# Expert pairs written out, a gather for two experts at a time, and small tensors in fewer packets

## The chip, the cores and the metric

The kernel runs on one core of a Trainium2 chip. The metric is the device time of one execution in microseconds (us). Engines: PE (TensorE, matmuls; PEld its weight loads), DVE (VectorE), ACT (ScalarE), POOL (GpSimd), SP (SyncE, which only issues DMAs). Each engine runs its own instruction stream, and they meet at counting semaphores. SBUF is on-chip memory of 128 partitions; PSUM is eight banks of 128 x 512 fp32 into which PE writes.

## The reference

A two-layer encoder on 256 tokens of width 1024: attention (four differential heads, four latent MLA heads), then a dense SwiGLU in layer 0 and a top-2-of-8 expert SwiGLU in layer 1. All weights are fp32 and most of the time goes to reading and multiplying them.

```python
for l in range(2):
    h = rmsnorm(x, norm_mix[l]); proj = h @ w_in[l]
    da_q, da_k, da_v, c_q, c_kv, k_rope = split(proj, (512, 512, 512, 256, 128, 32))
    # differential attention: softmax(q1 k1) - lam * softmax(q2 k2), rope on q and k
    lam = exp(sum(q1*k1)) - exp(sum(q2*k2)) + lambda_init       # learned 64-vectors
    o_da = rmsnorm(diff_attention(...), da_subln[l], 1e-5) * (1 - lambda_init)
    q  = rmsnorm(c_q,  mla_q_norm[l])  @ mla_w_uq[l]
    kv = rmsnorm(c_kv, mla_kv_norm[l]) @ mla_w_ukv[l]
    x = x + concat(o_da, softmax_attention(q, k, v)) @ w_out[l]
    h = rmsnorm(x, norm_ffn[l])
    if l == 0: x = x + (silu(h @ w_gate) * (h @ w_up)) @ w_down      # width 2816
    else:      # each token goes to 2 of 8 experts of width 3584
        for e in range(8): y += combine[:, e] * swiglu(h, w_gate[e], w_up[e], w_down[e])
return rmsnorm(x, norm_final)
```

## The kernel before, in words

**Weights.** Weights stream from HBM in tiles of 2 MB (`raw`, six slots in the expert stage, four units of 128x1024 each). For precision each unit is split: ACT writes `w_hi` (rounded to fp32r, L588, `high`), DVE writes `w_lo` = weight - `w_hi` (L904, `low`), in a ring of six units. The activations are split the same way. A product is three matmuls of 512 columns (L1376 to L1378): hi x lo operands in turn. PE frees a ring place with `unit_used`; ACT waits for that, DVE waits for ACT, PE waits for DVE, SP's loads wait for DVE.

**Experts.** Each expert has seven steps of 512 hidden columns; a step is a gate tile, an up tile and a down tile (in all 72 matmuls of 512 columns) and four transposes of the activation (`turn_act`, L1580). A mask matrix `pick` (128 tokens x 128 slots, one per token half) puts the tokens of an expert into slots: `gather(e)` (L1658) multiplies `h_hi` and `h_lo` by it, 32 matmuls of 128 columns, and ACT writes the four result banks to `g_hi`, `g_lo` (`gather_out`, L783). `turn_pick` transposes it, and `scatter` (L1734) sends the result back, which DVE adds to `x` (`add_out`, L1257). At the change of expert PE's order is: `turn_act` of the last step, `gather(e+1)`, `finish(e)` (last down tile), gate tile and up tile of e+1, `scatter(e)`, `turn_pick(e+1)`. ACT's is: two or three units of `high`, `gather_out`, four units, `y_out` (L790, waits for the last down unit), five units, silu. DVE's follows ACT's, with `choose` (writes `pick`, L1242) inside the second step.

**Loops.** PE loops over seven experts and writes out the eighth. ACT, DVE (L1318) and SP loop three times over a pair of experts and write out the last pair. The seven steps hold an inner hardware loop: two turns of two steps on ACT and DVE, five turns of one step on PE.

**Layer 0, start.** SP loads half of x, two norm tensors as rows, the first w_in tile in two halves, the second tile, then positions one element at a time, and broadcasts to 128 partitions the rope frequencies, four lambda vectors, and three gain rows (`latent_gain`, `sub_gain`), then w_uq and w_ukv. PE transposes the gain rows (L1586), then x (L1463). DVE's order is: w_lo of units 0 to 3, the norm, w_lo of units 4 and 5, the rope angles (L1136 to L1145), the lambda products (L1149 to L1151); then in `attention`: w_lo of 6 and 7, `tables` (ending in `neg_lam`, L1120), the rotation of k_pe, a wait for `small_loaded` >= 80 (five loads, w_ukv the last), `sub_scaled` (L988), and the normed `latent` (L993) that PE transposes (L1479). ACT's is alike: w_hi of 4 and 5, then sines and the exponentials of lambda (L734 to L737), then w_hi of 6 and 7.

**End.** `ending` adds the last scatter, sums squares, and writes four output pieces of 256 KB (L537).

Of the kernel before, what the change touches and what calls it, by code (L numbers as in the profile page):

```python
# [28 lines left out]
P = 128  # L29
D = 1024  # L30
S = 256
TOKS = S // P
KC = D // P
# [70 lines left out]

def gain_at(k, c):

    return (k % 2 * DEPTH + k // 2) * KC + c
# [65 lines left out]

def encoder(nc, x_in, positions, w_in, w_out, norm_mix, norm_ffn, lq1, lk1, lq2, lk2, da_subln, mla_q_norm, mla_w_uq,
# [5 lines left out]
    with ExitStack() as ctx:  # L180
# [20 lines left out]
        g_flat = [sb(f"g_{n}", [P, KC * P], F32R) for n in ("hi", "lo")]  # L201
        g_hi, g_lo = (a[:, :].rearrange("p (c s) -> p c s", c=KC) for a in g_flat)
        last_hi, last_lo = (a[:, :] for a in g_flat)
# [5 lines left out]
        oT_hi = [g_flat[0][:, :].rearrange("p (c t) -> p c t", c=KC // 2), aT_hi]  # L209
        oT_lo = [g_flat[1][:, :].rearrange("p (c t) -> p c t", c=KC // 2), aT_lo]  # L210
        gain = [sb(f"gain{i}", [P, D]) for i in range(2)]
        gain_cols = sb("gain_cols", [P, 2 * DEPTH * KC])
# [3 lines left out]
        gain_rows = gain[1][0:2 * DEPTH * KC, 2 * P:3 * P]  # L216
# [51 lines left out]
        junk = sb("junk", [P, Q_RANK])  # L268


        w_uq = sb("w_uq", [P, 2, ML_Q_COLS])
        w_ukv = sb("w_ukv", [P, KV_COLS])
        latent_gain = sb("latent_gain", [P, Q_RANK + KV_RANK])
        sub_gain = sb("sub_gain", [P, DA_V])
        sub_scaled = sb("sub_scaled", [P, DA_V])

        lam_vecs = view(arena[:, 0:4 * DEPTH * DA_DIM], "p (i l c) -> p i l c", i=4, l=DEPTH)
        lam_prod = view(arena[:, 512:512 + 2 * DEPTH * DA_DIM], "p (i l c) -> p i l c", i=2, l=DEPTH)
        angle = view(arena[:, 768:768 + TOKS * FREQS], "p (t c) -> p t c", t=TOKS)
        turns_f = view(arena[:, 896:896 + TOKS * FREQS], "p (t c) -> p t c", t=TOKS)  # L280
        lam_dots = sb("lam_dots", [P, 2, DEPTH])
        lam_exps = sb("lam_exps", [P, 2, DEPTH])
        neg_lam = sb("neg_lam", [P, DEPTH])
        pos_i = sb("pos_i", [P, TOKS], I32)
# [4 lines left out]
        cos_t = sb("cos_t", [P, TOKS, DA_DIM + ROPE])  # L289
        sin_t = sb("sin_t", [P, TOKS, DA_DIM + ROPE])  # L290
# [30 lines left out]
        pick = sb("pick", [P, TOKS, P], F32R)  # L321
        pickT = sb("pickT", [P, TOKS, P], F32R)
# [3 lines left out]
        bank = [psum[:, i, :] for i in range(8)]  # L326

# [7 lines left out]
        rope_in, lam_in = sem("rope_in"), sem("lam_in")  # L335
        gain_loaded = [sem(f"gain_loaded{i}") for i in range(2)]
# [69 lines left out]
        def _(sp):  # L406
# [17 lines left out]
            def load_rows(l):  # L424
                sp.dma_start(latent_gain[:, 0:Q_RANK], mla_q_norm[l:l + 1].to_broadcast([P, Q_RANK])).then_inc(small_loaded, 16)
                sp.dma_start(latent_gain[:, Q_RANK:], mla_kv_norm[l:l + 1].to_broadcast([P, KV_RANK])).then_inc(small_loaded, 16)
                sp.dma_start(sub_gain[:, :], da_subln[l:l + 1].to_broadcast([P, DA_V])).then_inc(small_loaded, 16)
# [1355 lines left out]
```

## Time and profile before

| what | value |
|---|---|
| median of 3 runs | 1437.46 us (1437.46 to 1438.53) |
| the profiled execution's own time | 1441.39 us |
| its span, first to last instruction | 1439.7 us |
| PE busy | 97% |
| DVE, ACT busy | 80%, 69% |
| HBM read | 415.84 MB, mean 290 GB/s |

The page of the profile gives the busy share of each engine. PE spans overlap (a matmul of 512 columns is shown with 0.39 us but the next starts 0.23 us later), so the costs below are taken from start to start. A row of the timeline that ends in [t <-who] says that the engine was idle t us and what ended it.

### The profile page before, as it was taken

To read this page: it belongs to the slowest core of one execution; us is meant where nothing else is said; L and a number is where in the kernel's file an instruction comes from. 1 tells how busy PE (TensorE), PEld (TensorE's weight loads), DVE (VectorE), ACT (ScalarE), POOL (GpSimd) and SP (SyncE) were. 2 spreads that over 40 slices of the span, in tenths; PEclk is the share of its full clock that TensorE was granted. 3 is DMA by queue.
4 is the path that set the end of the run, shared out by engine and by line. 5 is a ranking of instruction groups with operands and counts; after the bars stand their busy time and mean duration, and the time that the engine had idled before them with its cause. 6 is when DMAs were issued, how large, how long until landed. Compare 5 with 4: busy or idle time off the path is not lost.

```text
span 1439.7 us, 19740 instructions
## 1 busy us (share of the span) xinstructions
PE 1399.7 (97%) x6633; PEld 1163.9 (81%) x6633; DVE 1158.5 (80%) x1360; ACT 999.9 (69%) x1271; POOL 1.6 (0%) x13
## 2 busy tenths in 40 slices
PE   7999999999899999999999999999999999999997
PEld 6778888888688888888788888878888888888885
DVE  6784655467777988987998899789989979988996
ACT  6375444453757886887778688778878777777785
POOL 0000000000000000000000000000000000000000
PEclk9999999999999999999999999999999999999999
DMA  8415554374069997998899799889979989997970
GB/s 298 167 55 181 196 201 158 123 246 171 21 234 362 386 374 294 387 378 310 330 391 376 285 388 386 308 319 396 381 288 388 378 315 362 391 383 287 387 290 31
DMA packets 155382, 417.51 MB, mean 290 GB/s; under 512 B 5024, under 2 KB 10944, under 8 KB 147392
## 3 DMA queue, kind: packets, MB, share of 16 engines
q1 hardware_dynamic: 155184, 416.37, 77.4%
q10 hardware_dynamic: 144, 0.52, 0.1%
q8 instruction: 21, 0.34, 0.1%
q14 instruction: 33, 0.27, 0.1%
HBM read 415.84 MB, written 1.05 MB: 290 GB/s over the span
## 4 chain that ended last, share of the span: by engine, by line
PE 90%; DVE 4%; issue 2%; ACT 1%; SPq 1%; DMA 1%; DVEq 0%; ACTq 0%
PE psum L1376 27%; PE psum L1378 27%; PE psum L1377 27%; PE psum L1580 2%; PE psum L1658 2%; DVE w_lo L904 1%; DMA w_ukv<-in_mla_w_ukv 1%; PE psum L1542 1%; PE psum L1566 1%; PE psum L1634 1%; PE psum L1463 0%; SPq L421 0%; ACT arena L675 0%; DVE neg_max L1033 0%; PE psum L1734 0%
## 5 line engine op out<-in xcount | busy, mean ns | idle before, releaser
L904 DVE TENSOR_TENSOR w_lo<-raw,w_hi 128x1024 fp32r<-128x1024 f32 (+2 forms) x454 | 527.6, 1208 | 103.1 <-ACT w_hi L588 99.5
L588 ACT ACTIVATE w_hi<-raw 128x1024 fp32r<-128x1024 f32 (+2 forms) x454 | 462.3, 1048 | 128.4 <-PE psum L1378 123.3
L904 DVE TENSOR_TENSOR w_lo<-arena,w_hi 128x1024 fp32r<-128x1024 f32 x336 | 392.6, 1220 | 26.9 <-ACT w_hi L588 24.1
L588 ACT ACTIVATE w_hi<-arena 128x1024 fp32r<-128x1024 f32 x336 | 345.9, 1059 | 47.2 <-PE psum L1378 44.4
L1376 PE MATMUL psum<-w_hi,g_hi 128*128 128x512 f32 x928 | 367.6, 396 | 6.1 <-DVE w_lo L904 5.0
L1378 PE MATMUL psum<-w_hi,g_lo 128*128 128x512 f32 x928 | 362.2, 390 | 0.0
L1377 PE MATMUL psum<-w_lo,g_hi 128*128 128x512 f32 x928 | 361.4, 389 | 0.0
L1376 PE MATMUL psum<-w_hi,y_hi 128*128 128x512 f32 x568 | 222.0, 391 | 1.1 <-DVE y_lo L1104 1.1
L1378 PE MATMUL psum<-w_hi,y_lo 128*128 128x512 f32 x568 | 221.6, 390 | 0.0
L1377 PE MATMUL psum<-w_lo,y_hi 128*128 128x512 f32 x568 | 221.0, 389 | 0.0
L1376 PEld LDWEIGHTS psum<-w_hi,g_hi 128*128 128x128 f32 x928 | 175.3, 189 | 41.4 <-DVE w_lo L904 5.9
L1378 PEld LDWEIGHTS psum<-w_hi,g_lo 128*128 128x128 f32 x928 | 174.4, 188 | 37.3
L1377 PEld LDWEIGHTS psum<-w_lo,g_hi 128*128 128x128 f32 x928 | 174.8, 188 | 34.5
L1376 PEld LDWEIGHTS psum<-w_hi,y_hi 128*128 128x128 f32 x568 | 106.7, 188 | 23.0 <-DVE y_lo L1104 1.3
L1376 PE MATMUL psum<-w_hi,t_hi 128*128 128x512 f32 (+2 forms) x320 | 122.3, 382 | 2.8 <-DVE w_lo L904 2.7
L1378 PEld LDWEIGHTS psum<-w_hi,y_lo 128*128 128x128 f32 x568 | 106.6, 188 | 22.4
L1377 PEld LDWEIGHTS psum<-w_lo,y_hi 128*128 128x128 f32 x568 | 106.7, 188 | 21.8
L1378 PE MATMUL psum<-w_hi,t_lo 128*128 128x512 f32 (+2 forms) x320 | 120.6, 377 | 0.0
L1377 PE MATMUL psum<-w_lo,t_hi 128*128 128x512 f32 (+2 forms) x320 | 120.4, 376 | 0.0
L718 ACT ACTIVATE y_hi<-psum 128x512 fp32r<-128x512 f32 (+1 forms) x68 | 39.6, 591 | 88.7 <-PE psum L1580 88.7
L1104 DVE TENSOR_TENSOR y_lo<-psum,y_hi 128x512 fp32r<-128x512 f32 (+1 forms) x68 | 45.8, 681 | 44.4 <-ACT y_hi L718 40.8
L1376 PEld LDWEIGHTS psum<-w_hi,t_hi 128*128 128x128 f32 x320 | 60.6, 189 | 14.1 <-issue 2.6
(205 smaller groups left out, 909.4 us busy)
## 6 DMA issues: line engine op xcount, KB each, us to landing
raw<-in_moe_w_gate SPq DMA_DIRECT2D x28, 2048.0 KB, 9.7
raw<-in_moe_w_up SPq DMA_DIRECT2D x28, 2048.0 KB, 9.8
arena<-in_moe_w_up SPq DMA_DIRECT2D x28, 2048.0 KB, 9.5
arena<-in_moe_w_down SPq DMA_DIRECT2D x28, 2048.0 KB, 9.1
arena<-in_moe_w_gate SPq DMA_DIRECT2D x28, 2048.0 KB, 9.5
raw<-in_moe_w_down SPq DMA_DIRECT2D x28, 2048.0 KB, 9.4
raw<-in_w_in SPq DMA_DIRECT2D x6, 2048.0 KB, 13.8
raw<-in_ffn_w_gate SPq DMA_DIRECT2D x5, 2048.0 KB, 7.8
```

The costliest lines, as they stand in the source:

```text
L588: sc.activation(dst, src, ACT.Copy).then_inc(hi_ready, 1)
L718: sc.activation(aT_hi[:, 0:chunks, (at + t) * P:(at + t + 1) * P], bank[banks[t]][:, 0:chunks * P].rearrange("p (c t) -> p c t", c=chunks) ...
L904: ve.tensor_tensor(lo, src, hi, ALU.subtract).then_inc(lo_ready, 1)
L1104: ve.tensor_tensor(aT_lo[at], bank[banks[t]][:, 0:chunks * P].rearrange("p (c t) -> p c t", c=chunks), aT_hi[at].bitcast(F32), ALU.subtrac ...
L1376: pe.matmul(out_ap, a_hi, b_hi, start=first, stop=False)
L1377: pe.matmul(out_ap, a_hi, b_lo, start=False, stop=False)
L1378: return pe.matmul(out_ap, a_lo, b_hi, start=False, stop=last)
L1542: ins = pe.matmul(scores[j % 2][:, c, :], q, k, start=True, stop=True)
L1566: ins = pe.matmul(bank[6 + j % 2][:, c * P:(c + 1) * P], probsT[j % 2][:, c * S + kc * P:c * S + (kc + 1) * P], v, start=(kc == 0), stop=( ...
L1580: ins = pe.transpose(bank[banks[t]][:, c * P:(c + 1) * P], a[:, c, :], ident[:, :])
L1634: pe.matmul(bank[7][:, 0:P], ident[:, :], before[:, :], start=True, stop=True)
L1658: ins = pe.matmul(bank[GATHER_BANKS[g]][:, c * P:(c + 1) * P], src[:, t, k * P:(k + 1) * P], pick[:, t, :], start=(t == 0), stop=(t == TOK ...
```

## The change

1. **Experts.** PE, ACT, DVE and SP write out the three pairs in the first pass over the experts (the fallback pass for over-full experts, which does not run here, keeps its loops). PE's inner loop is four turns, and the last step has its `turn_act` between the second and third down unit, for all experts.
2. **Gather.** `pick` holds both experts of a pair side by side (256 columns), `g_hi`, `g_lo` are twice as large. One gather serves two experts: two parts of 16 matmuls of 256 columns, one part ahead of `finish`, one behind it. `choose` writes four pieces once in two experts.
3. **Start.** Both halves of x go by SP, the gain rows of five tensors by ACT's queue as rows; they are transposed together, and the gains of the latents and of the heads are folded into copies that exist anyway. Positions come as two rows and are transposed on PE; the lambda vectors come to one partition, and a matmul with ones spreads the result. `sub_scaled` and the broadcasts of gain rows are gone. Six fill matmuls run ahead of the first transpose.
4. **Order in layer 0.** w_hi and w_lo of units 4 and 5 come behind the sines and the lambda exponentials. `tables` waits for the spread lambda.
5. **Head norm** in two wide DVE operations for eight. **End:** two output pieces of 512 KB, both square roots ahead of the scaling.

```diff
-        gain_cols = sb("gain_cols", [P, 2 * DEPTH * KC])
+        gain_cols = sb("gain_cols", [P, 3 * P // KC])
...
-        pick = sb("pick", [P, TOKS, P], F32R)
+        pick = sb("pick", [P, TOKS, PAIR, P], F32R)
...
             def load_start():
-                sp.dma_start(pos_i[:, :], positions.rearrange("o (t p) -> p (o t)", p=P),
-                             allow_slow_non_contiguous=True).then_inc(rope_in, 16)
+                sp.dma_start(pos_i[:, :], positions.rearrange("o (t p) -> (o t) p", p=P)).then_inc(rope_in, 16)
                 sp.dma_start(freq[:, :], freqs.to_broadcast([P, FREQS])).then_inc(rope_in, 16)
...
-                    sp.dma_start(lam_vecs[:, i, :, :], vec.unsqueeze(0).to_broadcast([P, DEPTH, DA_DIM])).then_inc(lam_in, 16)
+                    sp.dma_start(lam_vecs[:, i, :, :], vec.unsqueeze(0)).then_inc(lam_in, 16)
...
                     if l == 0 and n == 0:
                         load_first()
+                        load_start()
...
-                    if l == 0 and n == 1:
-                        load_start()
-                        load_rows(0)
...
-                with sp.Fori(0, EXPERTS // PAIR - 1) as p:
-                    pair(p, p, True)
+                if unit0 == MOE_UNIT:
+                    for p in range(EXPERTS // PAIR - 1):
+                        pair(p, None, True)
... (ACT and DVE alike)
# ACT
+            for norm_w in (norm_mix, norm_ffn, mla_q_norm, mla_kv_norm, da_subln):
+                sc.dma_start(gain_rows[at:at + rows, :], ...).then_inc(gain_rows_loaded, 16)
...
             norm(0)
-            high(Place(0, 0), [4, 5])
             sc.wait_ge(angles, 1)
...
             sc.activation(lam_exps[:, :, :], lam_dots[:, :, :], ACT.Exp).then_inc(lam_exp, 1)
+            high(Place(0, 0), [4, 5])
             attention(0)
...
-                    gather_out(e + 1)
+                    if pair_no is not None:
+                        gather_out(pair_no, 0)
                     high(nxt, range(-1, 3))
+                    if pair_no is not None:
+                        gather_out(pair_no, 1)
                     y_out(nxt)
# DVE
-                ve.wait_ge(small_loaded, 80 * (l + 1))
-                ve.tensor_scalar(sub_scaled[:, :], sub_gain[:, :], 1.0 - lambda_init(l), None, ALU.mult)
...
-                            for hd in range(DA_HEADS):
-                                ... scalar_tensor_tensor(out=o, in0=o, scalar=o_r[...], in1=sub_scaled[:, :], ...)
+                            ve.tensor_tensor(o, o, o_r[:, t, :].unsqueeze(2).to_broadcast([P, DA_HEADS, P]),
+                                             ALU.mult).then_inc(h_ready, 1)
...
-                ve.wait_ge(lam_exp, 1)
-                chain(ve.tensor_tensor(neg_lam[:, :], lam_exps[:, 1, :], lam_exps[:, 0, :], ALU.subtract))
+                ve.wait_ge(lam_spread, 1)
...
+            ve.wait_ge(rope_in, 32)
+            ve.tensor_copy(pos_row[:, :], pos_i[:, :]).then_inc(pos_ready, 1)
             turn_x(0, 1)
             low(Place(0, 0), range(1, 4), REST)
             norm(0)
-            low(Place(0, 0), [4, 5])
...
+            ve.wait_ge(lam_exp, 1)
+            ve.tensor_tensor(lam_diff[:, :], lam_exps[:, 1, :], lam_exps[:, 0, :], ALU.subtract).then_inc(lam_ready, 1)
+            low(Place(0, 0), [4, 5])
             attention(0)
# PE
                 columns(place, 4, of_h, TOKS, (2, 3), FB)
+                if l == 0:
+                    pe.wait_ge(lam_ready, 1)
+                    pe.matmul(bank[7][:, 2 * P:2 * P + DEPTH], ones[0:1, :], lam_diff[:, :], ...).then_inc(lam_spread, 1)
                 pe.wait_ge(lat_ready, l + 1)
...
-                        for c in range(4):
-                            k = 4 * (g // 2) + c
+                        if part:
+                            pe.wait_ge(g_ready, p * 8 + (e0 * 4 + g + 1))
+                        for c in range(2):
+                            k = part * 4 + g // 2 * 2 + c
                             for t in range(TOKS):
-                                ins = pe.matmul(bank[...][:, c * P:(c + 1) * P], src[...], pick[:, t, :], ...)
+                                ins = pe.matmul(bank[...][:, c * S:(c + 1) * S], src[...], pick[:, t, :, :]..., ...)
...
+                        if n < PAIR - 1:
+                            finish(e, tail)
+                            gate(n + 1, nxt)
+                        elif more:
+                            gather(p + 1, 0)
+                            finish(e, tail)
+                            gather(p + 1, 1)
+                            gate(0, nxt, p * 8 + (8 + e0 * 4))
```

## Rows read from the trace of the kernel before

**Rows 1.** The page, busy time of PE (share of the span, instructions):
```profile
PE 1399.7 (97%) x6633; PEld 1163.9 (81%) x6633; DVE 1158.5 (80%) x1360; ACT 999.9 (69%) x1271; POOL 1.6 (0%) x13
```

**Rows 2.** The page, chain that ended last, shares by engine:
```profile
PE 90%; DVE 4%; issue 2%; ACT 1%; SPq 1%; DMA 1%; DVEq 0%; ACTq 0%
```

**Rows 3.** Windows, from gather to gather; columns: PE, PEld, DVE, ACT, POOL, clock, DMA:
```profile
549.49:673.01 123.52, 123.52 (x576) 103.25 (x576) 110.52 (x106) 96.17 (x105) 0.00 (x0) 1.00 0.95 357
673.01:800.24 127.23, 125.40 (x576) 104.40 (x576) 110.64 (x106) 96.64 (x105) 0.00 (x0) 0.99 0.93 347
...
923.76:1050.76 127.00, 123.81 (x576) 103.18 (x576) 110.34 (x106) 96.42 (x105) 0.00 (x0) 1.00 0.91 346
```

**Rows 4.** The chain in order of time (start, length, what), expert stage and one attention row:
```profile
81.80 0.86 PE psum L1542 x4
...
549.49 3.52 PE psum L1658 x32
...
696.59 3.02 issue
...
947.34 4.38 issue
```

**Rows 5.** The same chain around the first of these, in a narrow window:
```profile
699.61 0.06 DVEq L1318
```

**Rows 6.** Timeline of PE (start, length, engine, line, operation), 22 matmuls apart:
```profile
504.99 0.39 PE L1376 MATMUL psum<-w_hi,g_hi 128*128 128x512 f32 x1
...
509.98 0.39 PE L1377 MATMUL psum<-w_lo,y_hi 128*128 128x512 f32 x1
```

**Rows 7.** Timelines of PE, ACT and DVE at the change to the eighth expert:
```profile
1301.16 0.45 PE L1376 MATMUL psum<-w_hi,y_hi 128*128 128x512 f32 x1
...
1306.90 1.09 ACT L790 ACTIVATE y_hi<-psum 128x512 fp32r<-128x512 f32 x2 [1.15 <-PE psum L1378]
1307.88 4.85 ACT L588 ACTIVATE w_hi<-arena 128x1024 fp32r<-128x1024 f32 x5
...
1308.97 8.04 DVE L904 TENSOR_TENSOR w_lo<-arena,w_hi 128x1024 fp32r<-128x1024 f32 x7
```

**Rows 8.** Timeline of DVE ahead of the first gather:
```profile
432.37 0.60 DVE L1242 TENSOR_SCALAR pick<-slot_no,rank,mask 128x128 fp32r<-128x128 f32 x2
```

**Rows 9.** Timelines of SP and PE at the start:
```profile
6.22 3.02 SPq L432 DMA_DIRECT2D freq<-in_rope_freqs  x1
6.42 3.51 PE L1463 MATMUL psum<-ident,x 128*128 128x128 f32 x16
```

**Rows 10.** Timeline of DVE, layer 0, second and third tile:
```profile
20.80 0.16 DVE L1136 CAST pos_f<-pos_i 128x2 f32<-128x2 int32 x1
...
30.09 0.16 DVE L1120 TENSOR_TENSOR neg_lam<-lam_exps 128x2 f32<-128x2 f32 x1
...
33.32 0.23 DVE L988 TENSOR_SCALAR sub_scaled<-sub_gain 128x128 f32<-128x128 f32 x1 [1.03 <-DMA w_ukv<-in_mla_w_ukv]
...
33.67 1.41 DVE L993 SCALAR_TENSOR_TENSOR arena<-arena,lat_r,latent_gain 128x256 f32<-128x256 f32 x4
```

**Rows 11.** Timeline of ACT in the same stretch:
```profile
24.93 1.99 ACT L588 ACTIVATE w_hi<-raw 128x1024 fp32r<-128x1024 f32 x2
```

**Rows 12.** Timeline of PE in the same stretch:
```profile
27.28 0.50 PE L1376 MATMUL psum<-w_hi,t_hi 128*128 128x512 f32 x1 [0.64 <-DVE w_lo L904]
...
36.27 0.50 PE L1376 MATMUL psum<-w_hi,t_hi 128*128 128x512 f32 x1 [0.26 <-DVE w_lo L904]
...
37.60 0.63 PE L1377 MATMUL psum<-w_lo,t_hi 128*128 128x512 f32 x1
38.03 0.63 PE L1378 MATMUL psum<-w_hi,t_lo 128*128 128x512 f32 x1
```

**Rows 13.** Timeline of DVE, head norm of layer 1:
```profile
390.57 2.19 DVE L1055 SCALAR_TENSOR_TENSOR arena<-arena,o_r,sub_scaled 128x128 f32<-128x128 f32 x8
```

**Rows 14.** Timeline of SP at the end:
```profile
1434.33 2.27 SPq L537 DMA_DIRECT2D out_x<-arena  x4
```

More of the change, by code:

```diff
@@ L171, in at, with _dyn @@
         return ExpertPlace(unit, tile, e, fb)
+class MatmulPlace(Place):
+    def at(self, unit, tile, e=None, fb=None):
+        return MatmulPlace(unit, tile, e, fb)
+    def _dyn(self, n, per_expert, per_step):
+        for reg, per in ((self.e, PAIR * per_expert), (self.fb, per_step)):
+            if reg is not None:
+                n = reg * per + n
+        return n
 def encoder(nc, x_in, positions, w_in, w_out, norm_mix, norm_ffn, lq1, lk1, lq2, lk2, da_subln, mla_q_norm, mla_w_uq,
@@ L1427, in down_parts, with down @@
                 pe.sem_inc(unit_used, 1)
-            def down(place, i0, toks, banks, chunks, first, last, between=None):
+            def down(place, i0, toks, banks, chunks, first, last, between=None, at=0):
                 for c in range(chunks):
@@ L1471, in attention @@
                 turn_x(2 * l, 1)
-                columns(place, 0, of_h, TOKS, (0, 1), REST, x_since=2 * l)
+                columns(place, 0, of_h, TOKS, (0, 1), REST, x_since=2 * l, between=(1, turn_positions) if l == 0 else None)
                 columns(place, 4, of_h, TOKS, (2, 3), FB)
+                if l == 0:
+                    pe.wait_ge(lam_ready, 1)
+                    pe.matmul(bank[7][:, 2 * P:2 * P + DEPTH], ones[0:1, :], lam_diff[:, :], start=True, stop=True).then_inc(lam_spread, 1)
                 pe.wait_ge(lat_ready, l + 1)
@@ L1581, in turn_act, with keep_running @@
                     ins.then_inc(act_turned, 1)
+            def keep_running(n):
+                for _ in range(n):
+                    pe.matmul(bank[7][:, 0:P], ident[:, :], before[:, :], start=True, stop=True)
             pe.wait_ge(consts, CONSTS)
-            pe.wait_ge(gain_rows_loaded, 16 * 2)
-            n = 2 * DEPTH * KC
+            keep_running(6)
+            pe.wait_ge(gain_rows_loaded, 16 * 5)
+            n = GAIN_ROWS
             pe.transpose(bank[7][:, 0:n], gain_rows[:, :], ident[0:n, 0:n]).then_inc(gains_turned, 1)
@@ L1629, in _ @@
             ins.then_inc(routed_ps, 1)
-            def keep_running(n):
-                for _ in range(n):
-                    pe.matmul(bank[7][:, 0:P], ident[:, :], before[:, :], start=True, stop=True)
             keep_running(18)
@@ L1691, in steps @@
                         pe.wait_ge(aT_lo_ready, e * STEPS + i + (tok0 + 2))
-                        down(step, 8, 1, (5, 6), FB // P, False, False)
+                        down(step, 8, 1, (5, 6), FB // P, False, False, between=between)
+                    with pe.Fori(0, STEPS - 3) as i:
+                        step_of(step.plus(STEP_UNITS, STEP_TILES).turn(i), i, None)
                         turn_act(e * STEPS + i + (fb0 + 3), 1, (2,), FB // P)
-                    step = Place(step.unit, step.tile, e=reg)
@@ new lines, in experts @@
+                first = MatmulPlace(unit0, tile0)
+                gather(0, 0)
+                gather(0, 1)
+                gate(0, first, e0 * 4)
+                columns(first, 4, of_g(0), 1, (1,), FB)
+                if e0 == 0:
+                    pe.wait_ge(flag_ready, 1)
+                turn_pick(0)
+                if e0 == 0:
+                    for p in range(EXPERTS // PAIR - 1):
+                        pair(p, first.plus(p * PAIR * EXPERT_UNITS, p * PAIR * EXPERT_TILES), True)
+                else:
+                    with pe.Fori(0, EXPERTS // PAIR - 1) as p:
+                        pair(p, MatmulPlace(unit0, tile0, e=p), True)
```

295 lines of the change are left out of this document (165 added, 130 removed).

## The prediction

> **What bounds the kernel now.** I read the page first: PE is busy 97% of the span [rows 1], and the chain that ended last runs through PE for 90% [rows 2]. So an edit pays only where it takes PE's own work away or ends a moment in which PE starves; DVE at 80% and ACT at 69% matter only where they hand over late. Next I cut the expert stage, 988 us of the 1439.7, into windows that run from gather to gather [rows 3]. The window of the second expert shows PE busy 123.52 of 123.52 us: no idle time at all. Two windows are longer, 127.23 and 127.00 us, the ones behind the change to the third and to the fifth expert. The remaining four whole windows (the fourth, sixth, seventh and eighth experts) repeat 123.52. Then I asked the chain in order of time what lies in the two long ones: 3.02 and 4.38 us of "issue" [rows 4], and right behind the first a sequencer step of DVE on L1318 [rows 5], the head of DVE's loop over pairs. ACT, DVE and SP go round that loop twice; the last pair stands behind it in straight code, and its windows have no such gap. So DVE pays for a jump back over two experts of code. Last I walked through the first 40 us, where PE starves most, on three timelines [rows 9 to 12].
>
> **The gather.** Before, one gather is 32 matmuls of 128 columns in 3.52 us on the chain [rows 4], 0.110 us each, eight times: 28.3 us with a slightly longer first. After, one gather of 32 matmuls of 256 columns serves two experts: four times 32. No row shows a 256-column matmul of this type. Below: it can't well be cheaper than the 128-column one, 0.110. Above: the plain fp32 matmul of 256 columns in attention takes 0.86 / 4 = 0.215 [rows 4]. Between: 512 columns of the same fp32r type go at (509.98 - 504.99) / 22 = 0.227 [rows 6], or 0.113 for half of it. The weight products are of the gather's type and not of attention's, so I take 0.120 (0.113 and some fixed cost). After: 4 x 32 x 0.120 = 15.4 us. Term: **-12.9 us** (bounds -14.2 at 0.110 and -0.8 at 0.215).
>
> The Trainium skill (TensorE: Matmul & The Clock Gate, section LDWEIGHTS) puts a weight load at columns / 1.2 ns, 107 ns for 128, which would explain why 128 columns cost 0.110 here and not a quarter of 0.227. With its back-to-back formula (N/2.4 + 2.5 ns, 109 ns for 256) the term would be -14.3 us.
>
> **Does PE arrive too early once the gather is gone?** At the change inside a pair PE skips 3.5 us. The tight spot of a change is the fourth gate unit: at the eighth expert `finish` begins at 1301.16 and PE reaches the gate at 1301.16 + 24 x 0.227 = 1306.6, its fourth unit at 1306.6 + 18 x 0.227 = 1310.7. ACT starts `y_out` at 1306.90 and the next units at 1307.88; DVE's unit follows, 1308.97 to about 1310.1 (seven in 8.04) [rows 7]. Lead 0.6 us. But this chain starts from the end of `finish`, not from the gather, so at a change without gather all of it moves along and the lead stays. The last step's transposes sit between down units, which leaves 12 matmuls, 2.7 us, to hide the two evacuations of 0.6 and 0.7 us. Cost nothing; if that cover failed, 1.3 us at each change.
>
> At a change between pairs, part two of the gather (1.9 us) stands between `finish` and the gate, and ACT has to evacuate its four banks before `y_out`. The last bank can be read 1.9 us behind `finish`, so `y_out` starts 2.25 us later than now against PE's 1.9: the lead shrinks from 0.6 to about 0.25 us. Cost 0; bound 0.5 us, three times. `choose` is four operations in place of two once per pair, inside a step where DVE has slack; only at the very first gather PE waits for it: two pieces more at 0.60 / 2 [rows 8], **+0.5 us**.
>
> **Loops written out.** The two long windows fall to the length of the others: 3.71 + 3.48 = **-7.2 us** [rows 3]. Next late after that is nothing: in the straight last pair the same change runs at 123.52. The Trainium skill (Runtime: NRT & Kernel Launch, section Instruction fetch mechanics) says that a taken branch whose target lies outside the two-block window must fetch it first; the 3.02 us behind the jump [rows 4, 5] agree. The same sentence speaks against the change too, see the third rival.
>
> **The start.** Fill matmuls may let the transposes of x go faster than 3.51 / 16 = 0.22 us [rows 9], which would bring forward the first t_hi by some 0.8 us. Against it: two small gain copies, and DVE now waits behind w_lo of unit 0 for positions and frequencies, which queue behind 2.7 MB of x and w_in (in the trace the frequencies are issued at 6.22 [rows 9]). Net **+0.2 us**, bounds -1.0 and +1.0.
>
> **Layer 0, second tile.** Here I expect a loss. DVE's angles started at 20.80, behind w_lo of units 4 and 5 [rows 10]; now these follow the sines, a table load and the exponential, all of it 3.1 us earlier than before (20.80 less 17.7, the end of the norm). In the trace the first unit behind that sequence (ACT's from 24.93 [rows 11]) lets PE start at 27.28 [rows 12]. So PE can start the second tile at 27.3 - 3.1 = 24.2 us, where before it started at 21.0. Units 4 to 7 then follow without a gap: 48 matmuls at 0.227, end at 35.1 instead of 32.9.
>
> **Layer 0, third tile.** Before, DVE did `neg_lam` at 30.09, then tables and k_pe until 32.3, and stood until 33.32 for w_ukv [rows 10]; PE was idle from 32.9 to 35.1 and started the third tile at 36.27 [rows 12]. That wait goes. But DVE now waits in `tables` for the lambda matmul, which PE issues only behind its second tile, at 35.1. What follows on DVE is serial: 2.2 us from 30.09 to 32.3, 1.6 us from the reciprocal to the end of `latent` (1.41 in the row), less some 0.5 for cheaper forms: `latent` ready at 35.1 + 3.3 = 38.4, w_lo of unit 8 at 39.6, third tile at 39.8. Loss 39.8 - 36.3 = **+3.5 us**. Two idle stretches of over 3 us also give PE's clock occasion to fall: before, behind 2.2 us of idle time, seven matmuls took 0.43 us each [rows 12], 1.4 us in all, near the lower of its two levels (1.2 and 2.4 GHz). I add **+1.0 us**. Bounds of the two together: +1 to +8. Queued behind the waiting DVE are w_lo of units 8 to 11 and the rotation of q; SP's loads of the later tiles wait for them, with 13 us of PE work ahead.
>
> **Head norm.** Eight operations in 2.19 us [rows 13] become two of 512 columns, 1.3 us; the chain runs through them: 2 x -0.85 = **-1.7 us** (0 to -2). **End.** Square roots first bring the last half forward by 0.4 us; SP spends 2.27 us on four issues [rows 14], and two of them go, but the last piece is twice as large: **-0.6 us** (-1 to +0.3). Small loads of layer 1 and fewer broadcasts: PE doesn't wait for them; nothing, and if some wait shows, 1 us.
>
> **Sum**, against the profiled execution: -12.9 + 0.5 - 7.2 + 0.2 + 3.5 + 1.0 - 1.7 - 0.6 = -17.2 us; span 1439.7 to 1422.5, its own time 1441.4 to 1424.2. That execution is 3.9 us above the median of the runs, so the median goes from 1437.5 to 1420.3.
>
> **Rivals.**
> 1. *Layer 0 loses nothing.* If ACT and DVE get through their new order in time (lambda loaded early, few packets), the 4.5 us of loss vanish and some of the old idle time of 2.2 us too: 1410 to 1416, middle 1414. For it: w_ukv was the last to land. Against it: the order of DVE's stream is fixed, and `neg_lam` needs a matmul behind 48 others. Chance 0.13.
> 2. *256 columns at the fp32 rate.* 0.215 a matmul [rows 4], the gather saves 0.8 in place of 12.9: 1432. Against it: 512 columns of the same type at 0.227 [rows 6]. Chance 0.06.
> 3. *Slower: the inner loops' jumps stall as well.* Written out, DVE has eight copies of its inner loop instead of four, each at another place against the blocks in which code arrives, and each jumps back once. If a jump back has to fetch, DVE stands 3 to 4.4 us [rows 4], and PE lost 3.6 a time in the long windows [rows 3]. All eight: +28.8, 1449. It decides against the change from five of the eight (17.2 / 3.6 = 4.8). Against it: the windows of 123.52 hold such jumps and no idle time. Five or more: chance 0.03. One to three: mostly 1424 to 1431, chance 0.12. The skill's page named above has the same rule.
> 4. My forecast, 1416 to 1424: chance 0.66.
>
> **How the numbers follow.** Forecast 1420. The range takes the forecast's bounds, most of rival 1 and half of the mild form of rival 3: 1412 to 1428. A measurement of this kernel can tell some 0.2%, 3 us, from no change. Faster by more: 0.66 + 0.13 + 0.06 + 0.12 less a little = 0.96; same 0.01; slower 0.03.
>
> **What would show it.** Windows from gather to gather alternate, about 120 us inside a pair and 124 across, with none at 127; L1658's successor has 64 matmuls of each source and starts 0.12 us apart; no "issue" of 3 us on DVE. PE idle some 3 us before the second tile of layer 0 and again before the latent's transposes, and the third tile at 39 to 42 us. Wrong would be: a gather pitch of 0.2, PE waits on w_lo at the fourth gate unit, or a new issue gap inside an expert.

## The result and the profile after

| | before | after |
|---|---|---|
| median of 9 runs | 1440.40 us (1437.46 to 1443.94) | 1432.14 us (1429.84 to 1433.90) |
| profiled execution: own time, span | 1441.39, 1439.7 us | 1429.84, 1428.0 us |

The ratio is 0.9942, 95% interval 0.993 to 0.9954: 8.3 us less. The forecast was 17.2 us less, 1420 us with a range from 1412 to 1428. The direction holds, the size doesn't, and the time lies outside the range.

The page of the changed kernel, with its span, busy times and the chain's shares by engine, where [rows 1, 2] stood:

```profile
span 1428.0 us, 18457 instructions
PE 1390.2 (97%) x6520; PEld 1153.7 (81%) x6520; DVE 1156.5 (81%) x1349; ACT 998.1 (70%) x1273; POOL 1.6 (0%) x13
PE 93%; DVE 3%; ACT 2%; issue 1%; DMA 0%; ACTq 0%; DVEq 0%
```

Busy PE time fell by 9.5 us, and the chain's issue share went from 2% to 1%. The windows run here from an expert's first gate product to the next one's (columns as in [rows 3]: window, length, busy time and count of PE, PEld, DVE, ACT and POOL, the granted clock, DMA share, GB/s):

```profile
562.74:686.65 123.91, 123.91 (x576) 103.50 (x575) 111.05 (x108) 97.33 (x108) 0.00 (x0) 1.00 0.95 357
686.65:806.91 120.26, 120.26 (x545) 99.63 (x543) 110.02 (x104) 94.73 (x103) 0.00 (x0) 1.00 0.97 366
806.91:930.77 123.86, 123.86 (x576) 103.52 (x575) 111.05 (x108) 97.29 (x108) 0.00 (x0) 1.00 0.95 357
```

120 and 124 us in turn, PE never idle, no window of 127: the expert stage does what the forecast said. From the first gate product to the last product it takes 971.31 us and took 990.68, so 19.4 us less. The timeline of PE shows one part of a gather, where [rows 4] had 32 matmuls in 3.52 us:

```profile
677.35 0.64 PE L1734 MATMUL psum<-pick,t_hi 128*128 128x256 f32 x4
...
679.27 0.40 PE L1436 MATMUL psum<-w_hi,y_hi 128*128 128x512 f32 x1
```

16 matmuls in 1.92 us: 0.120 each, as taken. So the loss is elsewhere. The timeline of PE from the start to the third tile, which answers to [rows 9, 12]:

```profile
7.47 0.25 PE L1665 MATMUL psum<-ident,gain 40*128 40x40 f32 x1 [2.25 <-DMA gain<-in_da_subln]
7.66 1.97 PE L1526 MATMUL psum<-ident,x 128*128 128x128 f32 x16
12.27 0.44 PE L1436 MATMUL psum<-w_hi,t_hi 128*128 128x416 f32 x1 [2.64 <-DVE w_lo L946]
...
25.32 0.50 PE L1436 MATMUL psum<-w_hi,t_hi 128*128 128x512 f32 x1 [1.87 <-DVE w_lo L946]
...
26.48 0.63 PE L1437 MATMUL psum<-w_lo,t_hi 128*128 128x512 f32 x1
26.91 0.63 PE L1438 MATMUL psum<-w_hi,t_lo 128*128 128x512 f32 x1
...
38.04 0.38 PE L1544 MATMUL psum<-lam_diff,ones 1*128 1x2 f32 x2
41.84 0.66 PE L1550 MATMUL psum<-ident,arena 128*128 128x128 f32 x4 [3.42 <-DVE arena L1038]
...
42.97 0.57 PE L1436 MATMUL psum<-w_hi,t_hi 128*128 128x512 f32 x1 [0.26 <-DVE w_lo L946]
```

The second tile starts at 25.32 us (before 21.0), the third at 42.97 (before 36.27). A tile is 48 matmuls. Behind each of the waits of 2.64, 1.87 and 3.42 us some ten of them go at nearly twice their pitch: 26.48 to 26.91 is 0.43 us for 512 columns, and 0.227 is the rule. DVE, in the same stretch:

```profile
18.85 0.16 DVE L1183 COPY pos_f<-psum 128x2 f32<-128x2 f32 x1 [0.38 <-PE psum L1533]
...
38.53 0.23 DVE L1163 TENSOR_SCALAR neg_lam<-psum 128x1 f32<-128x1 f32 x2 [8.16 <-PE psum L1544]
...
40.77 1.01 DVE L1038 TENSOR_SCALAR arena<-arena,lat_r 128x256 f32<-128x256 f32 x4
41.70 4.63 DVE L946 TENSOR_TENSOR w_lo<-raw,w_hi 128x1024 fp32r<-128x1024 f32 x4
```

DVE stands 8.16 us for a matmul queued behind the whole second tile. The first row is a smaller wait of the same kind: DVE's norm is done, and the positions, which PE transposes in the middle of the first tile, come 0.38 us later. A wait that the forecast didn't have is at the first gather. The chain in order of time (start, duration, what; ACTq is ACT's sequencer) is:

```profile
440.81 0.17 DVE over_i L1283
...
441.00 0.49 ACTq L916
...
441.80 0.61 ACT g_hi L816
...
442.54 2.14 PE psum L1734 x16
```

L916 is ACT's load of the flag that chooses the fallback pass. DVE writes the flag behind `pick`, and ACT's first gather_out stands behind the load, so the second part of the first gather starts 1.0 us late.

In the two profiled executions the time went so (spans):

| stretch | before | after | change | forecast |
|---|---|---|---|---|
| to the third tile of layer 0 | 36.27 | 42.97 | +6.7 | +4.7 |
| to the first gather | 396.76 | 396.42 | -0.3 | -1.2 |
| first gather | 3.62 | 5.13 | +1.5 | +0.3 |
| expert stage | 990.68 | 971.31 | -19.4 | -20.4 |
| last product to end | 12.34 | 12.16 | -0.2 | -0.6 |
| span | 1439.7 | 1428.0 | -11.7 | -17.2 |

### The profile page after: what moved, and what is told of

Same layout as the page of the kernel before. It is cut to its first block, busy times and chain, and to the rows that moved or that the text cites. A ratio compares the mean times of both kernels' runs of the same rounds, so it can differ in the third digit from the quotient of the medians.

```text
span 1428.0 us, 18457 instructions
## 1 busy us (share of the span) xinstructions
PE 1390.2 (97%) x6520; PEld 1153.7 (81%) x6520; DVE 1156.5 (81%) x1349; ACT 998.1 (70%) x1273; POOL 1.6 (0%) x13
## 4 chain that ended last, share of the span: by engine, by line
PE 93%; DVE 3%; ACT 2%; issue 1%; DMA 0%; ACTq 0%; DVEq 0%
PE psum L1436 29%; PE psum L1438 29%; PE psum L1437 28%; PE psum L1653 2%; PE psum L1734 1%; PE psum L1639 1%; PE psum L1615 1%; DVE w_lo L946 1%; PE psum L1803 0%; PE psum L1802 0%; PE psum L1526 0%; ACT arena L702 0%; DVE neg_max L1077 0%; PE psum L1572 0%; PE psum L1562 0%
## 5 line engine op out<-in xcount | busy, mean ns | idle before, releaser
L1438 PE MATMUL psum<-w_hi,g_lo 128*128 128x512 f32 x896 | 349.6, 390 | 0.0
L1438 PEld LDWEIGHTS psum<-w_hi,g_lo 128*128 128x128 f32 x896 | 168.2, 188 | 36.2
L1438 PEld LDWEIGHTS psum<-w_hi,t_lo 128*128 128x128 f32 x320 | 61.6, 193 | 10.5
```

The costliest lines, as they stand in the source:

```text
L1438: return pe.matmul(out_ap, a_lo, b_hi, start=False, stop=last)
```

## Experiments

Three groups: the gaps of layer 0, the two gains of the expert stage, and the small terms with the clock. Ratios are to the kernel before, timed on the same chip in the same rounds; the changed kernel stands at 0.994.

**The changed kernel again.** No edit.

> The changed kernel itself, run again beside the next three, as their measure, and for a second profile of it. In its first nine runs spans went from 1428.0 us at a mean granted clock of 0.992 to 1432.1 us at 0.989, and the profiled one was the shortest. Theory (its spread is the clock, which falls in other of the gaps of layer 0 from run to run): median 1431 to 1433 us, ratio 0.993 to 0.995; the second profile has the same waits within 0.3 us, and any difference in span lies in stretches with a granted clock under 1. Rival (the spread is in the waits, for loads that land late): the waits differ by over 1 us between the two profiles.

Measured: 1431.71 us, ratio 0.994 (0.9925 to 0.9954), span 1429.9. The tiles start at 12.27, 25.19 and 42.83 us, within 0.15 us of the first profile; the expert stage takes 971.33. One wait differs: ahead of the first gather PE stands 1.19 us for `pick`, and 0.31 in the first profile. The rest is the clock. Windows over the first 60 us of the changed kernel, of this run with two later stretches, and of the run with both edits below (granted clock third from the end):

```profile
0.00:60.00 60.00, 47.27 (x198) 39.18 (x199) 36.43 (x93) 28.56 (x50) 1.60 (x13) 0.91 0.64 235
```
```profile
0.00:60.00 60.00, 48.15 (x199) 39.95 (x200) 36.48 (x94) 28.77 (x50) 1.59 (x13) 0.89 0.65 235
60.00:110.00 50.00, 46.14 (x262) 35.36 (x261) 37.15 (x89) 35.34 (x101) 0.00 (x0) 0.97 0.14 45
...
320.00:400.00 80.00, 76.24 (x400) 60.78 (x399) 56.68 (x130) 46.67 (x125) 0.00 (x0) 0.98 0.28 103
```
```profile
0.00:60.00 60.00, 53.77 (x236) 45.48 (x237) 42.57 (x105) 31.26 (x52) 1.60 (x13) 1.00 0.70 252
```

60 us at 0.91 and 0.89 are 5.4 and 6.6 us of missing clock; the same window of the kernel before has 0.97, 1.8 us. But the first 60 us don't make the 1.9 us between the two spans, since all three tiles start no later here. The difference comes up later: this run has 0.97 and 0.98 in the attention of the two layers (60 to 110 and 320 to 400 us), and the first profile has 1.00 in both. So apart from the wait for `pick`, which is over the 0.3 us allowed, the spread lies in the clock, as the theory said, but not at the tiles. One limit of this number: at the start it can read 1.00 while the matmuls are slow. In the third run 16 transposes take 3.7 us (2.0 in the changed kernel's first profile), and nine matmuls of the first tile go at 0.35 us for 0.19.

**The lambda matmul early.**

```diff
-                columns(place, 4, of_h, TOKS, (2, 3), FB)
-                if l == 0:
-                    pe.wait_ge(lam_ready, 1)
-                    pe.matmul(bank[7][:, 2 * P:2 * P + DEPTH], ...).then_inc(lam_spread, 1)
+                columns(place, 4, of_h, TOKS, (2, 3), FB, between=(0, spread_lam) if l == 0 else None)
```

> Changed kernel, with the matmul that spreads lambda moved from behind the second tile of layer 0 to behind its first unit (PE at about 27 us); the waits are the same. Theory (the third tile is late because DVE stands in the tables behind a matmul queued behind 48 others, 8.16 us in the trace of the changed kernel): DVE goes on at about 30.4 us, latent is ready at about 34 us, and the third tile starts at 38.5 to 39.5 us and not at 42.97; its first matmuls lose the slow clock too. Span and time fall by 4 to 5.5 us. Rival (DVE and ACT are behind in any case, since units 4 and 5 come late and w_lo of units 6 to 8 follow one another): the third tile starts at 42 us or later, the time falls by less than 1 us.

Measured: 1425.39 us, ratio 0.9896 (0.9879 to 0.9912). DVE no longer stands (first fence), and PE goes from the second tile straight into the third (second):

```profile
30.03 0.26 DVE L1160 TENSOR_SCALAR cos_t<-cos_t 128x192 f32<-128x192 f32 x1
30.32 0.23 DVE L1163 TENSOR_SCALAR neg_lam<-psum 128x1 f32<-128x1 f32 x2
```
```profile
38.40 0.60 PE L1552 MATMUL psum<-ident,arena 128*128 128x128 f32 x4
...
38.98 0.48 PE L1436 MATMUL psum<-w_hi,t_hi 128*128 128x512 f32 x1
```

The place of that one matmul cost 4.0 us at the third tile and 6.3 us in the time, somewhat more than the 4 to 5.5 expected. The rival, that DVE and ACT are late in any case, falls.

**Units 4 and 5 first.** `high(..., [4, 5])` and `low(..., [4, 5])` stand behind `norm(0)` again.

> Changed kernel, with w_hi and w_lo of units 4 and 5 back right behind the norm, ahead of sines and lambda exponentials, as in the kernel before. Theory (the order of the units costs only the gap ahead of the second tile): the second tile starts at 23.3 to 23.6 us, right behind the first, and not at 25.32; the clock doesn't fall there; the lambda matmul still stands behind the second tile, which ends at about 34.5 us (38.0 in the changed kernel); DVE reaches its wait before, so the third tile starts 5 us behind that end, at about 39 to 40. Time falls by 3 to 4 us. Rival (what is gained at the second tile is lost again at the third, since the lambda products come later by the time of two units, 1.6 us each on DVE): the third tile stays at 42 to 43 us, time within 1 us of the changed kernel.

Measured: 1428.25 us, ratio 0.9907 (0.989 to 0.9923). Second tile at 22.64 us, third at 39.10; PE still stands 3.4 us ahead of the latent's transposes. The gain of 3.5 us is within what was expected; the rival (all lost again at the third tile) falls.

**Both.** The lambda matmul is here behind the second unit.

> Changed kernel, with both edits: units 4 and 5 first, and the lambda matmul behind the second unit of the second tile. Theory (two separate gaps, order and place of the lambda matmul): second tile at 23.3 to 23.6 us, third tile right behind its end, at 35.5 to 36.5 us; time falls by 6.5 to 7.5 us, to a ratio of about 0.989 to the kernel before. Rival (the start of attention is bound by DVE's serial work, so that only one of the two gains can be had): third tile at 38.5 us or later, time falls by 4 us.

Measured: 1422.25 us, ratio 0.9867 (0.985 to 0.9883).

```profile
23.87 0.35 PE L1438 MATMUL psum<-w_hi,t_lo 128*128 128x416 f32 x1
24.06 0.39 PE L1436 MATMUL psum<-w_hi,t_hi 128*128 128x512 f32 x1
...
35.53 0.60 PE L1552 MATMUL psum<-ident,arena 128*128 128x128 f32 x4
...
36.10 0.48 PE L1436 MATMUL psum<-w_hi,t_hi 128*128 128x512 f32 x1
```

Both gaps are gone, the third tile is at 36.10, and neither the second nor the third tile has a slow matmul. The median fell by 9.5 us and not by 7: 6.9 us at the third tile, and the slow matmuls at the head of the third tile (some 1.6 us) went as well. The last 1 us has no place shown.

**Both, and the flag early.** ACT's `wait_ge(flag_ready, 1)` and `value_load` stand ahead of the last pair of experts.

> Changed kernel, with units 4 and 5 first, the lambda matmul behind the second unit of the second tile, and ACT's wait for the flag and its load of it moved ahead of the last pair of experts. Theory (in the changed kernel ACT reads the flag ahead of the first gather_out, 0.49 us at 441.0 us, and PE stands 1.04 us between the two parts of the first gather): the first gather takes 4.1 us and not 5.13, beside the 7 us in layer 0; time falls by 7.5 to 8.5 us, ratio to the kernel before about 0.988. Rival (PE stands there because four banks have to be read by ACT in any case): the first gather stays at 5.1 us, and the time is that of the run with the first two edits alone.

Measured: 1422.01 us, ratio 0.9867 (0.9851 to 0.9884).

```profile
431.03 0.74 PE L1739 MATMUL psum<-pick,t_hi 128*128 128x256 f32 x4 [0.32 <-DVE pick L1296]
...
434.96 0.40 PE L1439 MATMUL psum<-w_hi,g_hi 128*128 128x512 f32 x1
```

3.93 us in place of 5.13, without the gap: its cause is shown. 1.2 us can't be told in the medians, but this span, 1418.6 us, is the shortest of all profiled ones.

**Loops back.** The three pairs as a loop again on all four engines.

> Changed kernel, with the three pairs as a loop again on PE, ACT, DVE and SP; all else stays. Theory (the two gaps of 3 us behind the change to the third and fifth expert are the price of the jump back over two experts of code): they come back, 3 to 4 us each, and the time rises by 7.2 us (6 to 8.5). Rival (the larger gather buffer and the other order at the change have hidden the gaps in any case): under 2 us.

Measured: 1441.04 us, ratio 1.0002 (0.999 to 1.0014), 9.3 us above the changed kernel and a little outside the 6 to 8.5 expected. The two windows:

```profile
686.92:810.37 123.45, 120.45 (x544) 99.55 (x543) 110.02 (x104) 94.91 (x103) 0.00 (x0) 1.00 0.94 356
...
934.23:1059.14 124.91, 121.96 (x545) 100.65 (x543) 110.31 (x104) 95.09 (x103) 0.00 (x0) 0.99 0.94 352
```

They are 3.2 and 4.7 us longer than their likes; the second holds seven slow matmuls (1.5 us) behind the idle time. Sum 7.9, forecast 7.2.

**Only DVE written out, in the kernel before.** The other engines keep their loops.

> The kernel before, with the three pairs written out on DVE alone; PE, ACT and SP keep their loops. Theory (the two stretches of 3 us of issue behind the change to the third and fifth expert are DVE's jump back): both go, and the time falls by 7.2 us as in the forecast (6 to 8). Rival (ACT's or SP's jump ends as late as DVE's, which is only the last of them in the chain): one of them takes DVE's place and the time falls by under 2 us; in between, the gap that is left is that of the next engine.

Measured: 1434.74 us, ratio 0.9964 (0.9948 to 0.9981), 5.8 us less where 6 to 8 were expected; the interval holds both. All windows but the first are alike, two of them:

```profile
681.99:805.51 123.52, 123.52 (x575) 103.26 (x574) 110.52 (x107) 96.19 (x105) 0.00 (x0) 1.00 0.94 357
...
929.03:1052.55 123.52, 123.52 (x575) 103.25 (x574) 110.52 (x107) 96.19 (x105) 0.00 (x0) 1.00 0.95 357
```

The expert stage takes 983.49 us and took 990.68: the 7.2 us are DVE's jump alone, and no jump of PE, ACT or SP takes its place. The reading of [rows 5] is shown, as far as it names DVE's loop. Why the jump costs so much (the fetch of code, or the loop's own registers and addresses) these runs don't separate.

**The gather in 128 columns.** Each matmul of 256 columns becomes two.

> Changed kernel, with each gather matmul of 256 columns made into two of 128 columns (one for each expert of the pair), so 64 in place of 32 for a pair; buffers, order and waits stay. Theory (a matmul of this type costs 0.111 us at 128 and 0.120 us at 256 columns): each part of a gather takes 3.5 us and not 1.91, the time rises by 4 x (64 x 0.111 - 32 x 0.120) = 13.1 us. Rival (the gain from the gather came from the better place of its halves and not from the width): under 5 us.

Measured: 1445.14 us, ratio 1.0043 (1.0027 to 1.0058), 13.4 us above the changed kernel; the profiled span is 8 to 10 us above those of the changed kernel. The timeline and one window:

```profile
677.85 1.00 PE L1735 MATMUL psum<-pick,t_hi 128*128 128x128 f32 x8
```
```profile
563.24:690.44 127.20, 127.20 (x607) 106.79 (x606) 111.03 (x108) 98.17 (x108) 0.00 (x0) 1.00 0.94 353
```

The window is 3.3 us longer than 123.91, for 32 more matmuls: (3.3 + 32 x 0.120) / 64 = 0.111 each. The gain is the width's. The windows carry this, more than the medians do: the eight runs spread from 1439.93 to 1451.29 us at granted clocks of 0.994 to 0.985, so that 13.4 comes so near to the 13.1 expected is partly luck.

**No fill.** Without `keep_running(6)`.

> Changed kernel, without the six fill matmuls ahead of the first transposes. Theory (they warm PE for the transposes of x, 16 in 1.97 us against 3.51 before, and set off nothing else): the transposes take 3.5 us again, the first product starts about 1 us later (13.2 us), and the slow clock inside the first tile (12.85 to 15.9 us) stays: time +1 us. Rival (the early activity is what leads to the slow clock in the first tile): the first tile runs at full clock, its end is 0.5 to 1.5 us earlier than 23.3 us, time -1 us.

Measured: 1432.24 us, ratio 0.9947 (0.9932 to 0.9962), the same.

```profile
7.63 3.67 PE L1526 MATMUL psum<-ident,x 128*128 128x128 f32 x16
12.90 0.43 PE L1436 MATMUL psum<-w_hi,t_hi 128*128 128x416 f32 x1 [1.60 <-DVE w_lo L946]
```

The transposes are slow and the first product comes 0.6 us later. But this isn't shown to be the missing fill: with the same fill the 16 transposes took 1.97 us in the changed kernel's first profile, 2.89 in its second and 3.64 in the run with units 4 and 5 first. The first half of the first tile (24 matmuls) then runs at full clock (5.21 us for 6.39), as the rival said, but that isn't the missing fill's doing either: the run with units 4 and 5 first takes 5.19. And neither matters here, since the second tile waits for w_lo until 25.49 anyway.

**Small parts back.** Head norm in eight operations, the end with four pieces.

> Changed kernel, with the head norm in eight operations of 128 columns again in place of two of 512 (the second factor is a tensor of ones), and the end in the old form: four output pieces of 256 KB, each root ahead of its scaling. Theory by the two traces (PE's stretch to the output projection fell by 0.44 and 0.40 us, the end by 0.2 us): time +1.0 us. Forecast's own terms (1.7 for the head norm and 0.6 for the end): +2.3 us, 0.85 in each layer.

Measured: 1434.06 us, ratio 0.9959 (0.9944 to 0.9973): +2.4 with an uncertainty as large. The grouped rows of DVE for one layer, in this kernel and in the changed one:

```profile
L1099 DVE SCALAR_TENSOR_TENSOR arena<-arena,o_r,ones 128x128 f32<-128x128 f32 x8 | 2.2, 348 | 0.0
```
```profile
L1098 DVE TENSOR_TENSOR arena<-arena,o_r 128x512 f32<-128x512 f32 x2 | 1.3, 688 | 0.0
```

DVE pays 0.9 us less, but PE only 0.5: here its transposes start with the first half of the heads (wait of 0.39 us for L1099), and then wait 0.66 us for `g_hi`; in the changed kernel they run through and wait 0.91 there. By the stretches it is 0.51 us a layer and 0.2 to 0.4 at the end, 1.2 to 1.4 in all. The median alone would fit the forecast's 2.3 as well; it is the stretches that decide.

**x ahead of the gain rows**, on top of the three edits.

```diff
-            pe.wait_ge(gain_rows_loaded, 16 * 5)
-            pe.transpose(bank[7][:, 0:n], gain_rows[:, :], ...).then_inc(gains_turned, 1)
             attention(0)
...
                     turn_x(0, 0)
+                    pe.wait_ge(gain_rows_loaded, 16 * 5)
+                    pe.transpose(bank[7][:, 0:GAIN_ROWS], gain_rows[:, :], ...).then_inc(gains_turned, 1)
```

> Changed kernel, with the three edits of the combined run (units 4 and 5 first, lambda matmul behind the second unit of the second tile, flag read ahead of the last pair), and the transpose of the gain rows moved behind the first half of x's transposes. Theory (at the start PE stands 2.5 us for the last of five gain rows, with x already there): x is turned from 5.5 us on, the first product starts at 12.0 to 12.4 us and not at 12.98, and the time is 0.5 to 1.3 us below the combined run, near 0.986 of the kernel before. Rival (x lands no earlier than the gain row, or ACT's w_hi of unit 0 waits for w_in in any case): first product at 12.9 us, time the same.

Measured: 1421.34 us, ratio 0.9868 (0.9851 to 0.9885).

```profile
5.00 1.91 PE L1529 MATMUL psum<-ident,x 128*128 128x128 f32 x8
...
11.62 0.69 PE L1439 MATMUL psum<-w_hi,t_hi 128*128 128x416 f32 x1 [3.09 <-DVE w_lo L949]
```

The first product comes at 11.62 us, 1.36 earlier. But PE idles 3.09 us ahead of it, the first half of the first tile takes 7.32 us for 6.64, and at the third tile 0.7 us are left (35.60 for 36.29). The time is the same within the error; a gain of 0.5 to 1.3 us was expected.

**Fill in the two gaps.** `keep_running(14)` ahead of the second tile and `keep_running(26)` behind the lambda matmul, in the changed kernel.

> Changed kernel, with 14 matmuls of 128 columns into an unused bank between the first and the second tile of layer 0 and 26 behind the matmul that spreads lambda: they fill the two waits of 2.0 and 3.5 us with PE work, and nothing waits for them. Theory (the slow clock at the head of the second and third tiles follows from PE's idle time just ahead): the second tile starts at 25.3 as before but has no matmuls of 0.43 us, the third tile starts about 1.5 us earlier (41.5), and both tiles together end about 3 us earlier than in the changed kernel; time -3 us. Rival (the clock falls with the total load, or for idle time before that): the slow matmuls stay, time within 0.5 us.

Measured: 1431.47 us, ratio 0.9941 (0.9923 to 0.996), the same.

```profile
23.93 3.29 PE L1533 MATMUL psum<-before,ident 128*128 128x128 f32 x28
26.97 0.48 PE L1436 MATMUL psum<-w_hi,t_hi 128*128 128x512 f32 x1
...
38.36 6.07 PE L1533 MATMUL psum<-before,ident 128*128 128x128 f32 x52
...
44.84 0.48 PE L1436 MATMUL psum<-w_hi,t_hi 128*128 128x512 f32 x1
```

Both heads run at full clock: the third tile's first 24 matmuls take 5.5 us and not 7.16. But one call is two records, and the fill took 3.0 and 6.1 us, so the tiles start 1.7 and 1.9 us later and the gain is spent.

**The fill at the right size.** 8 and 14 calls.

> Changed kernel with the fill of the run before last (between the first and second tile of layer 0, and behind the matmul that spreads lambda) at the right size: one call of the fill turned out to be two matmul records of 0.109 us, so 28 and 52 of them took 3.0 and 6.1 us, longer than the waits of 2.0 and 3.5 us. Now 8 and 14 calls, 1.7 and 3.1 us. Theory (the slow heads of the tiles come from the idle time ahead, 10 and 9 matmuls with some 1.5 us lost each): the second tile starts at 25.3, the third at 41.5, both without slow matmuls; the fourth at 47.0 us where the changed kernel has 50.1; time -3 us, 1428.5. Rival (the clock given back here falls elsewhere): the head of the tiles is fast, but a later stretch loses as much, time within 1 us of 1431.7.

Measured: 1429.46 us, ratio 0.9928 (0.9916 to 0.994).

```profile
23.48 1.95 PE L1533 MATMUL psum<-before,ident 128*128 128x128 f32 x16
25.51 0.50 PE L1436 MATMUL psum<-w_hi,t_hi 128*128 128x512 f32 x1
...
41.59 0.50 PE L1436 MATMUL psum<-w_hi,t_hi 128*128 128x512 f32 x1 [0.26 <-DVE w_lo L946]
```

Neither head has a slow matmul, and the second half of the third tile starts at 47.16 us (50.13 and 49.91 in the two profiles of the changed kernel). The median is 2.3 us lower, but the intervals of the two ratios overlap; the rows decide. So idle time just ahead costs the clock, some 1.5 us a time, and filler takes that part back, but not the wait itself: the two edits that end the waits bring four times as much.

**The same for the first tile**, on top of the run with x first: 12 calls between x's transposes and the first product.

> The fastest kernel so far (units 4 and 5 first, lambda matmul behind the second unit, flag ahead of the last pair, x turned ahead of the gain rows), with 12 fill calls, 24 matmul records of 0.109 us, between the transposes of x and the first product: 2.6 us of the 3.3 us in which PE waits for w_lo. Theory (in that kernel the first product came 1.36 us earlier, at 11.62 us, but the first tile then took 7.32 us where 24 matmuls at 0.187 us each, with the unit waits, take 5.2 in the kernel that had no fall of the clock there; the idle time ahead is the cause): the first tile is fast, the second starts 1.0 to 2.0 us earlier than 23.57, at 21.6 to 22.6 us, unless w_lo of its units holds it; time 1419 to 1420.5. Rival (the first tile is bound by the hand-over of w_lo and not by the clock): second tile at 23.5 us, time 1421 to 1422.

Measured: 1421.91 us, ratio 0.9874 (0.9858 to 0.9889). The first half of the first tile takes 5.67 us for 7.32 and the second tile starts at 22.22, as the theory said. The third starts at 35.66 as before, since PE now waits 0.35 us for the latent and 0.26 for w_lo, and the time doesn't fall to the 1419 to 1420.5 expected: an earlier first tile no longer pays.

## Why the prediction was wrong

The two large terms, gather and loops, came as forecast. Two things failed. In the sum for the span, layer 0 was 2.0 us too small, a wait at the first gather was priced at nothing, and the head norm was taken as PE's whole path. And the base was wrong: the step from the profiled execution to the median cost 6.2 us, more than all misses within the span.

1. **Gather, -12.9: right.** Pitch 0.120; back in 128 columns each window across pairs is 3.3 us longer. The Trainium skill (TensorE: Matmul & The Clock Gate, Back-to-back issue gap) has N/2.4 + 2.5 ns for an isolated matmul, 0.109 us for 256 columns; the rows say 0.120.
2. **Loops, -7.2: right, and it is DVE's loop.** 7.2 us by DVE alone. No copy of an inner loop stalls, so rival 3 is out in every form. The Trainium skill (Runtime: NRT & Kernel Launch, Instruction fetch mechanics) says that a taken branch out of the two-page window waits for a fetch. The cost of the pair loops (7.9 us with the loops back) agrees with it; for the inner loops' jumps the rows show no price.
3. **The first gather was missed, +1.2.** "Does PE arrive too early" looked at changes inside the run, and the first gather was given only `choose` (+0.5, which it had). Splitting it into two parts made part two wait for ACT's first read, and ACT had the load of the flag ahead of it. Before, the same load stood at 434.6 us and ACT's first read at 435.44, both under the one gather that ran from 433.03 to 436.65: no half waited for a read of the other.
4. **Layer 0: the mechanism right, the size short by 2.0.** The wait of DVE behind the second tile is the one described, and from the tile's end to the third tile it took 5.0 us against 4.7. Most of the miss is ahead of it. The second tile started at 25.32, where 24.2 was taken and 0.2 for the start: DVE's norm ended 0.8 us later, and the wait of 0.38 for the positions was in no term. Its slow matmuls cost 1.6 us where 1.0 was taken. Of the three slow heads only this one counts: the first is mostly hidden by the second tile's wait for w_lo (without it, in the run with no fill, the second tile still starts at 25.49), and the third had its like before. So 0.9 + 0.7 + 0.3 us, and the third tile at 42.97 lies outside the 39 to 42 given; PE's idle time ahead of the second tile was 1.9 us and not some 3, since the first tile ended late itself. For the start the bound of +1.0 was the better value: PE stands 2.25 us for `da_subln`, the last of five small loads, while x is there at 5.0 us.
5. **Head norm, -1.7: -0.8 by the two traces, -1.0 by the run with it undone.** DVE saves 0.9 a layer as worked out, but was taken as the whole path. With eight operations PE overlaps the first half's transposes with the second half's norm; two wide ones end that cover.
6. **Expert steps, end, +1.0 and +0.4.** Windows of 120.2 and 123.9 where 120.0 and 123.84 were taken, and 0.2 us at the end for 0.6; both within their bounds.
7. **From the profiled execution to the median, +6.2: the other half of the miss.** The prediction took its profiled execution as 3.9 us above the median, from three runs, which are the three lowest of the nine; against these it is 1.0 above. That is 2.9. The remaining 3.3 are scatter of single executions: the changed kernel's profiled execution is the shortest of its nine, 2.3 below its median, and the kernel before's lies 1.0 above. The clock explains a part. The 15 runs of the changed kernel have mean granted clocks of 0.989 to 0.994, the 21 runs of the kernel before beside the second profile 0.990 to 0.997, and a line through either set gives 0.6 and 0.9 us of time for each 0.001 of clock. The changed kernel's profiled execution had 0.992 and its nine a median of 0.991, so at most 1 us; the rest stays open. In its two profiles the first 60 us hold somewhat under half of the missing clock (5.4 of 11.4 us and 6.6 of 15.7, from the means of 0.992 and 0.989).

So 5.5 us were missed within the span (2.0 + 0.9 + 1.2 + 1.0 + 0.4) and 6.2 around it. Rival 1 (layer 0 loses nothing) was no outcome of this change, but in kind it is its repair: both edits give 1422 us, not its 1410 to 1416.

The kernel with the three edits in layer 0 and at the flag beats both, at 0.9867 of the kernel before, 19 us less.

## What to carry to other kernels

When a value gets a new producer on a busy engine, look for the place in that engine's order where it is ready first, not where it was convenient: one matmul of two columns behind 48 others cost 4 us at the next tile and 6.3 in the time. An operation split in two for cover gets a new wait between the halves; ask what stands ahead of its reader the first time. And price a gap on PE as the gap and the slow matmuls behind it, and take the base from the median of many runs, not from one profiled execution.

## What the runs showed of the hardware

- The granted clock fell to the lower level (512 columns at 0.43 us in place of 0.227, near 1.2 GHz against 2.4) behind idle times of 1.9 and of 3.4 us, for 9 or 10 matmuls each time. The Trainium skill (TensorE: Matmul & The Clock Gate, What's actually happening) has the gate follow how busy the engine has been of late; these rows agree. It isn't one for one: behind 1.60 to 1.76 us of idle time ahead of the first tile, the tile's head was slow in some executions and at full speed in others.
- A call of a plain fp32 matmul of 128 columns is two records, 0.109 us each at full clock and 0.23, about twice that, in the fill at the start of the kernel.
- DVE's jump back over two experts of code cost PE 3.7 and 3.5 us in the kernel before, and 3.2 and 4.7 with the loops back; 1.5 us of the 4.7 are slow matmuls behind the idle time. The loops of PE, ACT and SP over the same code cost nothing that PE sees: with DVE's alone written out all windows but the first are 123.52.
